# Stick-breaking attention, first head pair: the low parts of the near banks on VectorE, their high parts earlier, and 14 unread products in place of 28

**Trace summary.** How to read it: one execution, slowest core, us unless ns; L and a number is a source line. 1 busy time by engine, 2 the same in 40 slices (tenths; PEclk the granted TensorE clock), 3 DMA queues, 4 the chain that set the end, 5 groups by cost and what they waited for, 6 DMA issues and landing times.

```text
span 2596.0 us, 52241 instructions
## 1 busy us (share of the span) xinstructions
PE 2540.4 (98%) x21981; PEld 2450.5 (94%) x21981; DVE 1300.3 (50%) x1739; ACT 916.7 (35%) x1384; POOL 283.3 (11%) x348
## 2 busy tenths in 40 slices
PE   7999999999999999999999999999999999999998
PEld 7999999998888899999999999999986699999998
DVE  4434346765655554343565443434557744343454
ACT  4222234454323432222343222222348832222244
POOL 2000002001223200000120000000243220000021
PEclk9999999998999999999999999999999999999999
DMA  5223222321011332323222442323303423232331
GB/s 149 81 84 94 86 81 93 97 81 32 20 36 49 111 89 84 94 88 90 85 94 82 126 132 85 88 90 87 119 13 107 147 81 86 92 87 91 91 100 57
DMA packets 308138, 225.96 MB, mean 87 GB/s; under 512 B 8270, under 2 KB 301567, under 8 KB 307967
## 3 DMA queue, kind: packets, MB, share of 16 engines
q1 hardware_dynamic: 307280, 224.26, 28.8%
q0 software_dynamic: 576, 0.00, 0.0%
q10 hardware_dynamic: 162, 0.04, 0.0%
HBM read 212.14 MB, written 12.13 MB: 86 GB/s over the span
## 4 chain that ended last, share of the span: by engine, by line
PE 95%; DVE 3%; ACT 1%; issue 1%; DMA 0%; POOL 0%; SPq 0%; DVEq 0%; POOLq 0%; ACTq 0%
PE ps L551 80%; PE ps L2425 1%; PE ps L570 1%; PE ps L2459 1%; PE ps L1824 1%; PE ps L1828 1%; PE ps L2467 1%; PE ps L2364 1%; PE ps L1572 0%; PE ps L2612 0%; PE ps L1835 0%; PE ps L1674 0%; PE ps L2461 0%; PE ps L2462 0%; PE ps L1659 0%
## 5 line engine op out<-in xcount | busy, mean ns | idle before, releaser
L551 PE MATMUL ps<-hx_hi,w_hi 128*128 128x288 f32 x3730 | 1070.6, 287 | 2.9 <-DVE w_lo L503 2.3
L551 PE MATMUL ps<-hx_lo,w_hi 128*128 128x288 f32 x3730 | 1066.8, 286 | 0.0
L551 PE MATMUL ps<-hx_hi,w_lo 128*128 128x288 f32 x3730 | 1066.8, 286 | 0.0
L488 ACT ACTIVATE w_hi<-raw 128x1024 fp32r<-128x1024 f32 (+1 forms) x362 | 374.6, 1035 | 1213.6 <-PE ps L551 1213.2
L551 PEld LDWEIGHTS ps<-hx_hi,w_hi 128*128 128x128 f32 x3730 | 704.9, 189 | 6.1 <-issue 2.5
L551 PEld LDWEIGHTS ps<-hx_lo,w_hi 128*128 128x128 f32 x3730 | 705.0, 189 | 0.3
L551 PEld LDWEIGHTS ps<-hx_hi,w_lo 128*128 128x128 f32 x3730 | 705.0, 189 | 0.0
L551 PE MATMUL ps<-hid_hi,w_hi 128*128 128x288 f32 x1920 | 552.4, 288 | 1.2 <-DVE hid_lo L2253 0.5
L551 PE MATMUL ps<-hid_lo,w_hi 128*128 128x288 f32 x1920 | 550.6, 287 | 0.0
L551 PE MATMUL ps<-hid_hi,w_lo 128*128 128x288 f32 x1920 | 550.5, 287 | 0.0
L503 DVE TENSOR_TENSOR w_lo<-raw,w_hi 128x1024 fp32r<-128x1024 f32 (+1 forms) x362 | 436.9, 1207 | 111.0 <-ACT w_hi L488 110.8
(11 more groups left out here) (477 smaller groups left out, 2244.0 us busy)
## 6 DMA issues: line engine op xcount, KB each, us to landing
raw<-in_ffn_w_in SPq DMA_DIRECT2D x176, 512.0 KB, 5.0
raw<-in_ffn_w_out SPq DMA_DIRECT2D x64, 512.0 KB, 4.0
raw<-in_a_w_in SPq DMA_DIRECT2D x33, 512.0 KB, 4.5
raw<-in_ffn_w_out SPq DMA_DIRECT2D x32, 384.0 KB, 3.5
raw<-in_ple_w_gate SPq DMA_DIRECT2D x8, 1024.0 KB, 5.2
raw<-in_w_kv SPq DMA_DIRECT2D x16, 512.0 KB, 4.2
k_page<-in_cache_k SPq DMA_DIRECT2D x16, 512.0 KB, 3.5
v_page<-in_cache_v SPq DMA_DIRECT2D x14, 512.0 KB, 4.9
```

The costliest lines, as they stand in the source:

```text
L488: nc.scalar.activation(w_hi[:, m, 0:k], s.view(m, slot), ACT.Copy).then_inc(w_hi_done, 1)
L551: last = nc.tensor.matmul(TILE[m][:, c0:c1], w[:, m, k], columns(h, k, c0, c1), start=k == 0 and a == 0, stop=k == k_all - 1 and a == 2)
```

**Starting point.**

| | before |
|---|---|
| median of three runs | 2597.86 us (2595.13 to 2600.98) |
| the profiled execution, its own time | 2598.09 us |
| its span in the profile | 2596.0 us |
| TensorE busy | 2540.4 us (98%) |
| VectorE, ScalarE, GpSimd busy | 1300.3, 916.7, 283.3 us |
| granted TensorE clock, mean | 0.99 |

**Task.**

```python
z = einsum('bqhd,bkhd->bhqk', q, k) * scale + bias
mask = k_pos[None, :] < q_pos[:, None]
log_keep = where(mask, log_sigmoid(-z), 0.0)          # -softplus(z)
after = cumsum(log_keep, axis=3, reverse=True) - log_keep
att = where(mask, exp(log_sigmoid(z) + after), 0.0)
o = einsum('bhqk,bkhd->bqhd', att, v)
```

**Change tried.** For the first pair alone, VectorE makes the three near low parts, right behind the near maxima and ahead of its work on the sample scores; GpSimd waits until they are done and makes the two far ones. ScalarE makes the three near high parts ahead of the two far logarithms instead of behind them. TensorE issues 14 unread products instead of 28. The other seven pairs are as they were.

```diff
             pool.wait_ge(at["q_sample"], 2)
-            low_parts(0, BANK_B + (BANK_C,), 0)
+            pool.wait_ge(at["lo"], 3)
             low_parts(0, BANK_A, 3)
...
             exps(0, BANK_A, 3)
+            high_parts(0, BANK_B + (BANK_C,), 0)
             lns(0, BANK_A, 3)
-            high_parts(0, BANK_B + (BANK_C,), 0)
             high_parts(0, BANK_A, 3)
...
             near(softplus, 0, at["max"])
+            for g, first in enumerate(BANK_B + (BANK_C,)):
+                dve.wait_ge(at["hi"], g + 1)
+                tt(bank_of(ls_lo[:, 0], first), bank_of(ls[:, 0], first), bank_of(ls_hi[:, 0], first).bitcast(F32), ALU.subtract
+                   ).then_inc(at["lo"], 1)
             after(dve, "zn")
...
             pe.wait_ge(at["made"], 5)
-            keep_warm(pe, 28, O_BANK)
+            keep_warm(pe, 14, O_BANK)
             for n in range(NP):
```

**Predicted.** It took TensorE's waits as the bound, with the near sums' 3.3 us lead lost waiting for the second pair's weights: 2597.9 + 0.5, and about 0.6 for the clock's risk, gives 2599.0 us, range 2595.5 to 2603.0.

**After the run.** The kernel needs nearly the same time, 0.17% more.

The changed kernel took 2602.14 us (median; before 2597.63 us beside it): ratio 1.0017, 95% interval 1.0010 to 1.0023. It is slower by about 4.5 us, inside the 0.2% that the forecast called no change, though the interval reaches past it, and 3.1 us above the predicted 2599.0 us. One of its 20 runs took 6754.52 us, and the ratio leaves that run out.

The account below looks back on a forecast made before the run.

Parts of the forecast that it names:

- the 0.2% that the forecast called no change: Whole kernel: a time within 0.2% of the kernel before, given 0.82; faster 0.06, slower 0.12.
- the near sums would start 3.3 us earlier: First pair on TensorE: near sums start once fourteen products end at 1917.1 and the third near low part near 1917.5.
- this lead would be lost at the next wait: Second pair's near scores wait for three weights, ending at 1925.5: 0.5 us lost, not 3.3 gained.
- the idle piece of 4.8 us: TensorE ahead of the second pair's near scores: idle some 4.8 us in one piece instead of two small ones.
- the fall of the clock: Scores and sums behind the idle piece: 8 to 10 us of work at half clock adds 4 to 5 us.
- the sum: Whole kernel: 2597.9 + 0.5, and about 0.6 for a share of the clock's risk, giving 2599.0 us.
- the rival: Behind TensorE's idle piece: half clock adds 4 to 5 us, about 2603.5 us; slower was given 0.12 overall.
- the slow stretch: Later in this pair, TensorE's clock already stands at 0.51; if it only moves forward, little changes.
- gets time back off the path: VectorE without GpSimd beside it: regains some time off the path; no size given.

**Why the prediction held in direction and missed the size.**

The main cause of the 4.5 us is TensorE's clock, not the work that was moved. The change lets TensorE run out of work in one piece of 4.47 us; from 2.6 us into it the granted clock stands at 0.50, that is at 1.2 of 2.4 GHz, for 10 us, and the stretch from the second head pair's first (near) scores to its last (far) ones takes 12.52 us instead of 8.72 us. With 18 unread products put into that piece and nothing else altered, the clock stayed at 1.00, the stretch took 8.73 us, and the kernel took the time of the one before (ratio 1.0000, 0.9989 to 1.0011). With the count cut to 14 in the old kernel and no operation moved, TensorE idled 3.62 us in one piece, the clock fell there too, and the kernel was slower by itself (ratio 1.0026, 1.0015 to 1.0036).

Point by point:

- The prediction said that the near sums would start 3.3 us earlier, because VectorE makes the low parts faster than GpSimd and ScalarE starts the high parts earlier. They started 3.38 us earlier, counted from the first score. Right.
- It said that this lead would be lost at the next wait, since VectorE's subtractions push back the far maxima, and ScalarE does those high parts and the sample tokens' two activations ahead of the first weights; the net would be 0.5 us late. Measured: 0.32 us late, by that chain. Right. Putting 28 products back, which takes most of the lead of the near sums away, left the second pair's near scores at the same 17.66 us behind the first score: the lead was worth nothing.
- It saw the idle piece of 4.8 us (measured 4.47 us) and named the fall of the clock as the strongest way to a slower kernel, at 4 to 5 us and about 2603.5 us. But the sum took only 0.6 us for it, about one part in seven of that price. That is the step that failed: the term measured 3.80 us in the profile, so what was told as the rival is what happened. The median of 2602.14 us lies between the sum's 2599.0 us and the rival's 2603.5 us, nearer to the rival; it is inside the range of 2595.5 to 2603.0 us because the range was wide, not because the sum had the cost.
- It allowed that the slow stretch which the kernel had already, some 20 us later, would only move forward. It did not: it came again (7.1 us at a mean clock of 0.53), and the new one came on top.
- It said that VectorE, without GpSimd beside it, gets time back off the path. It did: the two operations on the sample tokens' `ls_new` took 1.91 and 2.19 us before and 1.22 us each after, and none of TensorE's later scores came sooner for it.

The rows of the kernel before held the sizes. Its 28 products covered 6.65 us of the wait for the near low parts, and the gaps left were 0.52 and 0.78 us, with the clock at 1.00 through both. Taking 14 products away frees 3.2 us (6.65 less 3.46); since the next wait does not move, those 3.2 us come back as idle time, and as the near sums now stand ahead of it, in one piece with the gap that was there. What half clock costs stood there too. Two products of the running sums on the chain of waits, the first row at a granted clock of 1.00, the second in the later slow stretch:

```profile
1921.65 0.17 PE ps L2459 x2
1945.06 0.32 PE ps L2459 x2
```

So the size of the piece and the price could be read. And the same profile shows, ahead of the attention, that the clock fell 1.5 and 1.3 us after the end of TensorE's two longest idle pieces between 20 and 2500 us, of only 1.34 and 1.63 us (the rows that end these pieces, then the windows behind them, with the clock third from the end):

```profile
668.47 0.74 PE L1578 MATMUL ps<-ident,kn_s 128*64 128x128 f32 x5 [1.34 <-DVE vb_s L1301]
706.15 1.02 PE L1572 MATMUL ps<-kb_s,dx_s 64*64 64x64 f32 x14 [1.63 <-DVE dx_s L1309]
```
```profile
670.00:673.40 3.40, 3.40 (x22) 3.28 (x21) 2.73 (x4) 0.31 (x1) 0.00 (x0) 0.51 0.00 0
707.60:710.80 3.20, 3.20 (x66) 3.20 (x64) 1.56 (x4) 0.32 (x1) 0.00 (x0) 0.50 0.00 0
```

Whether the idle pieces or the small products there brought the fall is not shown. But an idle piece three times as long was forecast, and it deserved more than one seventh of the fall's price.

The Trainium skill ("TensorE: Matmul & The Clock Gate", section "HAM oscillation — how this bites in real kernels") describes waits that let the clock fall, so that the work after each starts at the lower one. The traces here agree for the idle pieces of 4.47 and 3.62 us: the products behind them begin at 0.50. Behind two others, of 3.23 us (the near weights moved ahead on ScalarE) and 1.87 us (the change with 28 products), the first products still ran at 1.00, and the clock fell 0.3 and 0.6 us later.

What stays open: how often the clock falls behind the piece of 1.87 us that is left when the change keeps its 28 products (ratio 1.0006, 0.9995 to 1.0017). One profile shows a fall; a share was not measured.

**What to carry to other kernels.**

Work that is brought forward to stand ahead of a wait which does not move buys nothing, and the wait behind it grows by as much; follow the consumer's next wait through each engine's order before counting a gain. On TensorE such a merged wait has a second price, the clock: put its full half-clock cost in the sum, from rows of the same kernel. Unread products are placed by the gaps that they cover: those put where the wait now was gave the time back.

**What the runs showed of the hardware that was not expected.**

A fall of the clock is not tied to one long gap. In the change the clock fell during the piece of 4.47 us, some 2.6 us into it; in the change with 28 products it fell 0.6 us after a piece of only 1.87 us had ended. It also fell with TensorE busy: the later slow stretch of the kernel before shows 6.30 of 6.30 us busy at 0.50, and it begins in a group of 16 products on one column each (64x1), with no idle time in the 4 us ahead of it. The other profiles have it too, and its cause stays open. A fall also lasted differently each time: some 10 us at 0.50 in the change, at least 6.3 us in the old kernel with 14 products, and 20 us with the near weights ahead, where the later slow stretch runs into it.

GpSimd and VectorE slow each other. VectorE's maximum on 64x1024 took 1.91 us and its mask product 2.19 us while GpSimd made low parts beside them, and 1.22 us each in the change, where GpSimd had ended its low parts at 1923.87 us. GpSimd's low part beside them took 2.26 us, against at most 1.29 us for any in the change:

```profile
1921.29 1.91 DVE L2267 TENSOR_TENSOR ls_new<-ls_new,zb_new 64x1024 f32<-64x1024 f32 x1 [2.74 <-ACT ls_new L2114]
...
1923.23 2.19 DVE L2269 TENSOR_TENSOR ls_new<-ls_new,lt_s 64x1024 f32<-64x1024 f32 x1
```
```profile
1923.92 1.22 DVE L2271 TENSOR_TENSOR ls_new<-ls_new,zb_new 64x1024 f32<-64x1024 f32 x1 [2.73 <-ACT ls_new L2114]
1925.17 1.22 DVE L2273 TENSOR_TENSOR ls_new<-ls_new,lt_s 64x1024 f32<-64x1024 f32 x1
```

The first two are of the kernel before, the others of the change. The Trainium skill ("SBUF — State Buffer", section "SBUF: two separate sides") says that a VectorE operation with two SBUF inputs and a GpSimd operation that reads SBUF take turns at a shared pair of ports. These durations agree. Here it cost no time that the runs show: the change with its idle piece filled has the faster VectorE too, and its second and third pair's scores and the end of its attention still came 0.32 to 0.86 us later than in the kernel before.
